# A two-layer hybrid encoder: the second mixer takes its latents first, and the recurrence inputs move behind the attention loop

**Profiler page.** One profiled execution on the slowest core, in us unless ns is written; L12 is line 12 of the kernel. 1 busy time (PEld: TensorE's weight loads), 2 busy tenths in 40 slices (PEclk: granted clock), 3 DMA queues, 4 the chain that ended last, 5 costly groups with the idle time before them and its releaser, 6 DMA issues.

```text
span 1937.3 us, 31350 instructions
## 1 busy us (share of the span) xinstructions
PE 1881.9 (97%) x11292; PEld 1638.4 (85%) x11292; DVE 1306.1 (67%) x1903; ACT 915.3 (47%) x1574; POOL 235.5 (12%) x208
## 2 busy tenths in 40 slices
PE   6999999999999999999999999999999999999996
PEld 5899988777878889998888999888776788999885
DVE  7789833567555678983357989435785677898424
ACT  4455523427556445552243555324477543555222
POOL 2100000210224210000021000002246221000001
PEclk9999999999989999999999999999999999999998
DMA  4232332222211223233222232322311022323321
GB/s 156 68 128 87 127 111 87 102 86 54 91 44 44 87 69 127 89 127 109 87 87 87 97 121 90 126 96 86 112 65 45 22 75 78 112 106 111 128 87 44
DMA packets 36205, 177.18 MB, mean 91 GB/s; under 512 B 12560, under 2 KB 13072, under 8 KB 15520
## 3 DMA queue, kind: packets, MB, share of 16 engines
q1 hardware_dynamic: 33696, 172.55, 26.3%
q10 hardware_dynamic: 2240, 3.01, 0.4%
q0 software_dynamic: 192, 0.59, 0.1%
HBM read 174.04 MB, written 2.10 MB: 91 GB/s over the span
## 4 chain that ended last, share of the span: by engine, by line
PE 91%; DVE 4%; ACT 2%; POOL 1%; issue 1%; DMA 0%; POOLq 0%; ACTq 0%; DVEq 0%
PE ps L310 29%; PE ps L312 28%; PE ps L311 28%; PE ps L1469 1%; DVE wl L280 1%; DVE xgl L358 1%; PE ps L1492 1%; ACT wh L276 1%; PE ps L999 1%; PE ps L1071 1%; POOL xg L2308 1%; PE ps L1198 0%; POOL acc L392 0%; PE ps L1061 0%; PE ps L981 0%
## 5 line engine op out<-in xcount | busy, mean ns | idle before, releaser
L310 PE MATMUL ps<-xgh,wh 128*128 128x256 f32 (+1 forms) x1504 | 511.8, 340 | 22.8 <-DVE xgl L358 13.4
L312 PE MATMUL ps<-xgh,wl 128*128 128x256 f32 (+1 forms) x1504 | 505.0, 336 | 0.0
L311 PE MATMUL ps<-xgl,wh 128*128 128x256 f32 (+1 forms) x1504 | 504.1, 335 | 0.0
L280 DVE TENSOR_TENSOR wl<-raw,wh 128x2048 fp32r<-128x2048 f32 (+1 forms) x93 | 215.1, 2313 | 368.5 <-ACT wh L276 368.4
L310 PE MATMUL ps<-tmh,wh 128*128 128x256 f32 (+1 forms) x1344 | 411.0, 306 | 0.0
L311 PE MATMUL ps<-tml,wh 128*128 128x256 f32 (+1 forms) x1344 | 410.1, 305 | 0.0
L312 PE MATMUL ps<-tmh,wl 128*128 128x256 f32 (+1 forms) x1344 | 409.6, 305 | 0.0
L276 ACT ACTIVATE wh<-raw 128x2048 fp32r<-128x2048 f32 (+1 forms) x93 | 176.5, 1898 | 370.0 <-PE ps L312 368.8
L310 PEld LDWEIGHTS ps<-xgh,wh 128*128 128x128 f32 x1504 | 285.2, 190 | 58.1 <-issue 18.5
L311 PEld LDWEIGHTS ps<-xgl,wh 128*128 128x128 f32 x1504 | 285.2, 190 | 29.6 <-issue 1.9
L312 PEld LDWEIGHTS ps<-xgh,wl 128*128 128x128 f32 x1504 | 285.1, 190 | 29.6
(11 more groups left out here) (284 smaller groups left out, 2571.4 us busy)
## 6 DMA issues: line engine op xcount, KB each, us to landing
raw<-in_units SPq DMA_DIRECT2D x161, 1024.0 KB, 4.9
x<-in_xT ACTq DMA_DIRECT2D x4, 512.0 KB, 7.3
outT<-x SPq DMA_DIRECT2D x8, 256.0 KB, 2.1
relb<-in_rpb SPq DMA_DIRECT2D x64, 24.0 KB, 2.1
cosA<-in_rope_a ACTq DMA_DIRECT2D x1, 256.0 KB, 2.6
sinA<-in_rope_a ACTq DMA_DIRECT2D x1, 256.0 KB, 2.9
cosD<-in_rope_d POOLq DMA_DIRECT2D x1, 256.0 KB, 3.1
sinD<-in_rope_d POOLq DMA_DIRECT2D x1, 256.0 KB, 3.0
```

Of the source, the lines that this page charges most:

```text
L280: nc.vector.tensor_tensor(wl[:, c % 2, 0:n], raw[:, c % 2, 0:n], wh[:, c % 2, 0:n].bitcast(F32), ALU.subtract).then_inc(w_lo, 1)
L310: nc.tensor.matmul(dst, lh, rh, start=first, stop=False, skip_group_check=onto)
L311: nc.tensor.matmul(dst, lh, rl, start=False, stop=False, skip_group_check=onto)
L312: return nc.tensor.matmul(dst, ll, rh, start=False, stop=last, skip_group_check=onto)
```

**Old kernel.**

- median of 3 runs: 1939.47 us (1933.19 to 1940.31)
- profiled execution: 1939.11 us, span 1937.3 us
- busy share: TensorE 97%, VectorE 67%, ScalarE 47%, GpSimd 12%
- chain that ended last: TensorE 91%, VectorE 4%, ScalarE 2%, GpSimd 1%, issue 1%
- ScalarE, in the second mixer: eight tanh 5.00 us, a table load 1.28, pairs of exponentials 1.32, eight roots 4.28, four gelu 2.19, a split of 128 x 2048 1.9, of 128 x 1536 1.48
- VectorE, there: split of 128 x 2048 2.3 us, of 128 x 1536 2.84, a product of 128 x 512 from 0.6 to 0.7, a reciprocal of 128 x 512 3.3
- GpSimd, there: a product of 128 x 512 1.3 us
- TensorE, there: an input block about 5.5 us, a group of three 128 x 512 passes about 0.7

**Task.**

```python
for l in range(DEPTH):                       # DEPTH = 2, x is 512 x 1024, float32
    x = x + 0.5 * swiglu(rmsnorm(x, ffn1_norm[l]), ffn1_wg[l], ffn1_wu[l], ffn1_wd[l])   # d_ff 2816
    h = rmsnorm(x, mix_norm[l])
    x = x + (even_mixer if l % 2 == 0 else odd_mixer)(h, ...)
    x = x + 0.5 * swiglu(rmsnorm(x, ffn2_norm[l]), ffn2_wg[l], ffn2_wu[l], ffn2_wd[l])
return rmsnorm(x, final_norm)

def odd_mixer(h, w_in, w_out, ...):          # the second mixer
    xc, gc, cq, ckv, kr = split_cols(h @ w_in, [512, 512, 256, 128, 32])
    u = centred_conv(xc, conv_w, conv_b)     # 4 taps
    hr = (rg_lru(u, wa[0], ba[0], wx[0], bx[0], lam[0], False)
          + rg_lru(u, wa[1], ba[1], wx[1], bx[1], lam[1], True))
    oc = gelu(gc) * hr
    od = mla_attention(cq, ckv, kr, gq, gkv, wuq, wukv, cos, sin)
    return concatenate([oc, od]) @ w_out

def rg_lru(x, w_a, b_a, w_x, b_x, lam, reverse):
    r_t, i_t = sigmoid(x @ w_a + b_a), sigmoid(x @ w_x + b_x)      # block-diagonal
    log_a = -8 * r_t * softplus(-lam)
    a, mult = exp(log_a), sqrt(-expm1(2 * log_a))                  # mult is 1 at the first step
    h[t] = a[t] * h[t-1] + mult[t] * i_t[t] * x[t]

def mla_attention(cq, ckv, kr, gq, gkv, wuq, wukv, cos, sin):
    q = rmsnorm(cq, gq) @ wuq                # 8 heads, 64 + 32 rotary
    k_nope, v = rmsnorm(ckv, gkv) @ wukv     # 8 heads, 64 + 64
    # rotary on q's last 32 and on kr, then softmax(q k / sqrt(96)) v in float32
```

**Patch.** The input weights are laid out anew: the three latent blocks and the rotary key come first, then the four convolution inputs, then the four gelu inputs, one of these between the gates of the first and the second channel chunk. The latents' squares, sums and roots follow at once. ScalarE takes the first tap of the convolution and the copies of the latents; the clamp before the root becomes the root's bias. The roots of the recurrence, and its input products (now on VectorE), come behind the attention loop. The up-projections are interleaved: a key, two values, a query, the rotary turns, and the scores of the first two steps, before the last queries. Tiles: the normed input keeps memory of its own, the queries go into its first half, the recurrence inputs into the gates'. In the output stage the splits of the units and of the recurrence pieces are in another order. The core of the diff:

```diff
+        qnh, qnl = xgh[:, 0:4, :], xgl[:, 0:4, :]
         vdh, vdl = xgh[:, 4:8, :], xgl[:, 4:8, :]
         def bt(g):
-            return xg32[:, KD * (g % 2) + g // 2, :]
+            return iu[:, g, :]
...
+        INB = [(BO + i // 2, i % 2, P) for i in range(10)] + [(BO + 6, i, P) for i in range(2)]
         N_IN = len(INB)
-        U_GATE, U_UKV, U_UQ, U_WO = BO + 4, BO + 7, BO + 8, BO + 9
+        U_GATE, U_UKV, U_UQ, U_WO = BO + 5, BO + 7, BO + 8, BO + 9
...
-            for i in range(2, 8):
+            odd_block_pe(pe, 2)
+            odd_block_pe(pe, 3)
+            pe.wait_ge(csq_sum, 1)
+            nc.tensor.matmul(ps[:, 5, :], ones[:, :], sqt[:, 1, :], start=True, stop=True).then_inc(cs_done, 1)
+            pe.wait_ge(csq_done, 3)
+            nc.tensor.matmul(ps[:, 6, :], ones[:, :], acc[:, :], start=True, stop=True).then_inc(cs_done, 1)
+            for i in range(4, 9):
                 odd_block_pe(pe, i)
-
-            pe.wait_ge(csq_sum, 1)
-            pe.wait_ge(in_read, 6)
+            pe.wait_ge(cstd_done, 2)
             pe.wait_ge(std_done, 5)
...
+                    odd_block_pe(pe, 9)
                 if d == 0:
                     pe.wait_ge(u_lo, c + 1)
...
+            key(kn_bank(0), 0)
+            for t in range(2):
+                value(t)
             pe.wait_ge(w_lo, U_UQ + 1)
-            pe.wait_ge(vd_lo, 1)
-            query(5, 512, True)
-            pe.wait_ge(vd_lo, 2)
-            query(6, 640)
+            pe.wait_ge(in_read, 11)
+            query_pe(2, 512)
+            pe.wait_ge(in_read, 12)
+            query_pe(qn_bank(0), 0)
+            pe.wait_ge(r_sin_done, 1)
+            pe.wait_ge(qr32_done, 1)
+            turn(4, qr32[:, 0, :])
+            for t in range(2, TT):
+                value(t)
+            pe.wait_ge(kn_lo, 1)
+            key(kn_bank(1), 1)
+            query_pe(2, 640)
+            pe.wait_ge(qn_lo, 1)
+            query_pe(qn_bank(1), 128)
+            mla_scores_pe(pe, 0, 0)
+            pe.wait_ge(qr32_done, 2)
+            pe.wait_ge(r_sin_done, 2)
+            turn(4, qr32[:, 1, :])
+            mla_scores_pe(pe, 0, 1)
             pe.wait_ge(vd_lo, 3)
-            query(7, 0)
+            key(kn_bank(2), 2)
             pe.wait_ge(vd_lo, 4)
-            pe.wait_ge(qr32_done, 1)
-            turn(0, qr32[:, 0, :])
-            pe.wait_ge(kn_lo, 1)
-            query(1, 128)
-            pe.wait_ge(kn_lo, 2)
-            pe.wait_ge(qr32_done, 2)
-            turn(2, qr32[:, 1, :])
-            pe.wait_ge(kn_lo, 3)
-            query(3, 256)
-            pe.wait_ge(kn_lo, 4)
-            query(4, 384)
-            mla_scores_pe(pe, 0, 0)
-            mla_scores_pe(pe, 0, 1)
+            key(kn_bank(3), 3)
+            mla_scores_pe(pe, 1, 0)
+            mla_scores_pe(pe, 1, 1)
+            query_pe(qn_bank(2), 256, True)
+            pe.wait_ge(qn_lo, 2)
+            query_pe(qn_bank(3), 384)
...
             split_hi(act, BO + 1)
             norm_act(act, 4, 4)
             split_hi(act, BO + 2)
-            split_hi(act, BO + 3)
-            u_hi_act(0)
-            split_hi(act, U_GATE)
-            u_hi_act(1)
-            u_hi_act(2)
-
-            act.wait_ge(in_read, 7)
-            act.wait_ge(std_done, 5)
             act.wait_ge(rstd, 5)
             act.wait_ge(ssum_done, 5)
-            nc.scalar.activation(sqt[:, 0, :], cq[:, 0, :], ACT.Square).then_inc(csq_done, 1)
-            nc.scalar.activation(sqt[:, 1, :], cq[:, 1, :], ACT.Square).then_inc(csq_done, 1)
+            act.wait_ge(pad_done, 2)
+            for k in range(2):
+                act.wait_ge(in_read, k + 1)
+                nc.scalar.activation(sqt[:, k, :], cq[:, k, :], ACT.Square).then_inc(csq_done, 1)
+            act.wait_ge(in_read, 3)
             nc.scalar.activation(acc[:, :], cq[:, 2, :], ACT.Square).then_inc(csq_done, 1)
+            cs_sqrt(0)
+            cs_sqrt(1)
+            split_hi(act, BO + 3)
+            conv_first(0)
+            u_hi_act(0)
+            split_hi(act, BO + 4)
+            conv_first(1)
+            u_hi_act(1)
+            split_hi(act, U_GATE)
+            conv_first(2)
+            conv_first(3)
+            u_hi_act(2)
+            sig(0)
+            sig(1)
+            for k in range(3):
+                act.wait_ge(cqn_done, k + 1)
+                nc.scalar.activation(cqh[:, k, :], cq[:, k, :], ACT.Copy).then_inc(cq_hi, 1)
+            u_hi_act(3)
+            sig(2)
+            sig(3)
             split_hi(act, U_GATE + 1)
-            for z, n in enumerate((256, 128)):
-                act.wait_ge(cs_done, 2)
-                nc.scalar.activation(sqt[:, z, :], ps[:, z, :], ACT.Sqrt, bias=col(C_EPS),
-                                     scale=1.0 / n).then_inc(cstd_done, 1)
...
+            for g in range(4, 8):
+                sig(g)
+            split_hi(act, U_UKV, n=1024)
...
-            split_hi(act, U_UKV, n=1024)
-            for g in range(8):
-                act.wait_ge(vv_done, g + 1)
-                nc.scalar.activation(th[:, g, :], th[:, g, :], ACT.Sqrt).then_inc(mult_done, 1)
-            split_hi(act, U_UQ, n=1536)
...
+                if g == 3:
+                    split_hi(act, U_UQ, n=1536)
...
-            act.wait_ge(bt_done, 8)
+            kn_hi_act(act, 0)
+            vd_hi_act(act, 0)
+            vd_hi_act(act, 1)
+            qr32_act(act, 0)
+            qn_hi_act(act, 0)
...
             mla_act(act)
+            for g in range(8):
+                act.wait_ge(vv_done, g + 1)
+                nc.scalar.activation(th[:, g, :], th[:, g, :], ACT.Sqrt,
+                                     bias=col(C_TINY)).then_inc(mult_done, 1)
             for c in range(4):
                 act.wait_ge(in_read, 9 + c)
                 nc.scalar.activation(gc[:, c, :], gc[:, c, :], ACT.Gelu_apprx_tanh).then_inc(gelu_done, 1)
+            split_hi(act, U_WO + 2)
             for c in range(4):
                 act.wait_ge(oc_done, c + 1)
                 if c == 0:
                     act.wait_ge(SM["pv"], 16)
                 nc.scalar.activation(xgh[:, 4 + c, :], gc[:, c, :], ACT.Copy).then_inc(omix_hi, 1)
-                if c == 0:
-                    split_hi(act, U_WO + 2)
-            for j in (3, 4):
-                split_hi(act, U_WO + j)
+                if c == 1:
+                    split_hi(act, U_WO + 3)
+            split_hi(act, U_WO + 4)
...
             split_lo(dve, BO + 2)
             evac(2)
             evac(3)
-            for i in range(4, 8):
-                if i % 2 == 0:
-                    split_lo(dve, BO + i // 2 + 1)
-                evac(i)
-                conv_dve(dve, i - 4)
-                if i > 4:
-                    u_lo_dve(i - 5)
-            split_lo(dve, U_GATE + 1)
-            u_lo_dve(3)
-
-            for z in range(2):
-                dve.wait_ge(cstd_done, z + 1)
-                nc.vector.reciprocal(sqt[:, z, :], sqt[:, z, :]).then_inc(crs_done, 1)
+            cs_rec(0)
+            evac(4)
+            split_lo(dve, BO + 3)
+            conv_dve(dve, 0)
+            evac(5)
+            u_lo_dve(0)
+            cs_rec(1)
+            split_lo(dve, BO + 4)
+            conv_dve(dve, 1)
+            evac(6)
+            u_lo_dve(1)
+            evac(7)
+            split_lo(dve, U_GATE)
+            conv_dve(dve, 2)
...
-            for k in range(3):
-                dve.wait_ge(cqn_done, k + 1)
-                nc.vector.tensor_copy(cqh[:, k, :], cq[:, k, :]).then_inc(cq_hi, 1)
+            conv_dve(dve, 3)
+            evac(8)
+            u_lo_dve(2)
+            u_lo_dve(3)
+            evac(9)
+            split_lo(dve, U_GATE + 1)
             for k in range(3):
                 dve.wait_ge(cq_hi, k + 1)
                 nc.vector.tensor_tensor(cql[:, k, :], cq[:, k, :], cqh[:, k, :].bitcast(F32),
                                         ALU.subtract).then_inc(cq_lo, 1)
-            split_lo(dve, U_GATE + 2)
-
-            for g in range(8):
...
             prep_dve(dve)
-            mla_max_dve(dve, 0)
-            mla_dve(dve)
             def oc_dve(c):
+                for g in (2 * c, 2 * c + 1):
+                    dve.wait_ge(one_done, g + 1)
+                    nc.vector.tensor_tensor(bt(g), iu[:, g, :], th[:, g, :], ALU.mult).then_inc(bt_done, 1)
                 for g in (2 * c, 2 * c + 1):
                     rev = slice(None, None, -1) if g % 2 else slice(None)
                     dve.wait_ge(bt_done, g + 1)
                 nc.vector.tensor_tensor(xgl[:, 4 + c, :], gc[:, c, :], xgh[:, 4 + c, :].bitcast(F32),
                                         ALU.subtract).then_inc(omix_lo, 1)
+            od_lo_dve(dve, 3)
             oc_dve(0)
-            od_lo_dve(dve, 3)
-            oc_dve(1)
-            oc_lo_dve(0)
             dve.wait_ge(w_lo, U_WO + 2)
             split_lo(dve, U_WO + 2)
+            oc_lo_dve(0)
+            oc_dve(1)
             oc_lo_dve(1)
+            split_lo(dve, U_WO + 3)
```

(158 more changed lines are left out.)

83 lines of the change are left out of this document (31 added, 52 removed).

**After the run.** The kernel needs nearly the same time, 0.44% more.

| | before | changed |
|---|---|---|
| median (before: the first three runs among them) | 1937.53 us (9 runs, 1933.07 to 1940.31) | 1946.25 us (9 runs, 1943.71 to 1947.97) |
| ratio to before, 95% interval | | 1.0044, 1.0036 to 1.0052 |
| profiled execution, span | 1939.11, 1937.3 us | 1944.95, 1943.2 us |
| norm ahead of the mixer to the last attention copy (the front) | 174.89 us | 170.48 us |
| last attention copy to the next norm (the output stage) | 53.12 us | 63.23 us |

What follows compares the result with a forecast made beforehand. The prediction took TensorE, busy 97% of the span, to bound the kernel. Its terms were 1939.5 - 5 (front) + 7.5 (output stage) = 1942 us, range 1934 to 1949, with chances 0.05 faster by over 0.5%, 0.82 within, 0.13 slower.

Steps and rivals of the forecast that it cites:

- TensorE bounds the kernel: Whole kernel: TensorE is busy 97% of the span, so only its idle or slow-clock time in the second mixer can change.
- wins about 5: Second mixer, front ahead of the attention loop: less TensorE time lost, a gain of about 5 us.
- The loss of 4.1 us behind the first input blocks: Front, 1390 to 1400 us: TensorE's lost 4.1 us goes, as the latents' squares, sum and root finish behind four input blocks.
- The kept losses: Front: TensorE time still lost after the change, near 6 to 8 us.
- the 11.8 us: Front before the change: TensorE's lost time in three windows, 4.1, 5.6 and 2.1 us, together 11.8.
- the query weights' wait: Front, between last gate and query weights: TensorE waits on ScalarE and VectorE work, 2.6 us, nearly as much again for clock.
- 16 to 17: Front, last gate to query weights: ScalarE and VectorE work of about 16 to 17 us against some 14 us of TensorE work.
- The full split among the sigmoids: Front, between the fourth and fifth pair of sigmoids: a full split holds the gates for up to 2 us.
- The chain of rotary product, sum, copy and low part ahead of the first scores: Front, before the first attention scores: the rotary chain holds up about 1.5 us.
- a new 6 us wait, plus 1 to 2 for the clock: Output stage, last weight unit: TensorE waits 6 us for all four recurrence pieces, plus 1 to 2 for clock, about 7.5.
- near 1569: Output stage: VectorE's list of split, recurrence pieces and copies ends near 1569 us; TensorE came at about 1562.6 before.
- The strongest way to the other side: Whole kernel: the front loses nearly nothing (11 us won) and the late pieces cost 6, giving 1934.5 us.

**Why the prediction was right, and which terms were too small.**

The prediction was 1942 us, 1934 to 1949, as a front that wins 5 us and an output stage that loses 7.5. Measured were 1946.25 us against 1937.53, a ratio of 1.0044 (1.0036 to 1.0052): inside the range and, but for the upper end of the interval, inside the half per cent that was given 0.82. Both signs were right. The size was not: a net loss of 2.5 us was forecast and about 8.5 came, and a range from 5.5 us under the kernel before to 9.5 over it is easily met. The output stage's loss was sized too small and the front's gain too large.

- That TensorE bounds the kernel and only its idle and slow-clock time moves: held. It is busy 97% of the span in both kernels (1881.9 and 1880.1 us), and the difference is its waits and its clock.
- Front, "wins about 5": 4.4 in the two single traces (174.89 to 170.48 us), but 3.1 in two other traces with the same front, and 1.4 by repeated executions of the kernel with the new front and no loss behind it (0.4 over to 3.1 under the kernel before). So this term was too large too. The loss of 4.1 us behind the first input blocks went, as said. The kept losses, put at 6 to 8 us, were 10.2 in the trace (read the same way, as width less busy time times clock in windows of 10 us); it was luck that the sum came near 4.4, as the 11.8 us they were taken from left out 2.7 us that the front before also loses, in stretches that were not counted.
- The terms of the kept losses: the query weights' wait was put at 2.6 us with nearly as much for the clock, and took 1.7 with the clock at 1.00. The work named for it adds up to 14.6 us and not to "16 to 17", and took 13.9, as VectorE's split of 128 x 1536 took 1.75 us and not 2.84. The full split among the sigmoids was given up to 2 us and cost 1.0. The chain of rotary product, sum, copy and low part ahead of the first scores was put at 1.5, and cost waits of 1.4 and 2.8 us, behind the second of which TensorE ran at a clock of 0.50 for some microseconds.
- Output stage, "a new 6 us wait, plus 1 to 2 for the clock": the mechanism was right, the step that failed is this term's size. The wait was 7.6 us and the slow clock about 2.5, 10.1 together. VectorE's list was put to end "near 1569", 37 us behind the last attention copy, and its fourth piece came 38.0 us behind it; 0.7 us of that is the eight roots, which took 5.02 us instead of the 4.28 counted. Of the 1.6 us by which the wait was too small, this list makes 1.0, and most of the rest is that 1569 less 1562.6 is 6.4 and was taken as 6. For the 1 to 2 us of clock no row was named; matmuls ran for about 5 us at half speed, which is the 2.5.
- The strongest way to the other side, a front that loses nearly nothing (1934.5 us), did not come: the changed kernel's front still loses 10.2 us, 4.1 of them in the ten from 1440 to 1450 us.

The main cause of the outcome is the output stage behind the attention loop, which grew from 53.12 to 63.23 us. TensorE reaches the last output unit and waits 7.6 us for the fourth recurrence piece, then runs at half clock for 5 us. Two things make the piece late, each worth about half. One is work moved behind the loop (roots on ScalarE, products on VectorE): with it left out alone, the stage took 58.7 us and the kernel 1939.78. The other is the new order of VectorE's list: the split of the third output unit, and the wait for it, comes ahead of the last three recurrence pieces and not of the last two, and the split of the last output unit ahead of two of them and not of none. With the old order alone the stage took 58.25 us and the kernel 1939.59. With both undone (the work left out) the stage was 53.13 us and the kernel 1935.26, the whole loss of the stage. Putting the roots (on ScalarE) and products (on GpSimd) back ahead of the first copies of the attention's keys, with the new front kept, was no way out: the stage was 53.13 us, but the front 177.75 instead of 170.48, and the kernel 1942.28.

Giving only the products back to GpSimd was none either: with the changed order the kernel took 1945.87 us, and with the old order 1941.38, since GpSimd and VectorE held each other up.

What stays open: how the late work's half divides between roots and products, as no run leaves out one of them alone. The gain of the front is smaller by repeated executions (ratio 0.9993 with the late work left out, interval 0.9984 to 1.0002) than in the two single traces (4.4 us). The clock may be part of it: of six traces with the same front two were 1.3 us longer, with a clock of 0.66 and 0.69 in place of 0.83 around the first scores. The single trace of before also lies 1.6 us over the median of its kernel. Which of the front's many changes make its gain was not measured. Nor was it tried whether the split of the third output unit in another place would save the version with GpSimd's products.

**What to carry to other kernels.**

Work that is moved off a critical stretch lands on another: add up the list of each engine from the landing place to the next thing TensorE needs, in the order in which it is issued, and put it against TensorE's arrival. A split that must wait, for its buffer or for another engine's list, costs its wait too when it is placed ahead of work that could run: here reordering alone, with no work added, was worth half of a 10 us loss. To size a new wait of TensorE, count the half-clock stretch behind it as well, here 2.5 us behind a wait of 7.6 and 1.8 behind one of 3.3. And compare stages in more than one trace before a difference of a microsecond or two is believed.

**What the runs showed of the hardware.**

- VectorE and GpSimd hold each other up when both read two tiles. With the products back on GpSimd and nothing else changed, two scans of 128x512 took 4.47 us instead of 2.33, a sum 1.60 instead of 0.69, and a product on GpSimd up to 3.41, where it takes 1.3 alone. With the order of before as well, the eight products took 14.6 us, 1.82 each. Giving VectorE's 4.9 us of products to GpSimd won 0.4 us of TensorE's wait (7.6 to 7.2).
- After 7.6 us without a matmul TensorE's granted clock was 0.50 and came back to 1.00 about 5 us after the first matmul; with the old order alone and a wait of 3.3 us the mean of the ten microseconds around it was 0.83. The same wait of 2.8 us ahead of the first scores left a clock of 0.83 over ten microseconds in four executions and of 0.66 and 0.69 in two.
- Eight roots of 128x512 took 4.28 us before and 5.02 with a column (one value per partition) as bias in place of VectorE's clamp ahead of them. They ran in another place too, but in the kernel that puts them back ahead of the loop they took 5.01, so the place is not the reason; a kernel with the bias alone was not run. The page "ScalarE: Activation LUTs" of the Trainium skill (What ACT_TABLE_LOAD costs) states that an operand of one value per partition adds about 93 ns to an activation; the rows agree, as 5.02 less 4.28 over eight roots is 0.09 us each.
